# Last stage of a decoder layer: a buffer for every tile of x, two weight slots in place of four during the merge, and the normalisation split differently over the engines

### What does this kernel compute?

```python
p_a = jnp.einsum('btv,vd->btd', o_a, w_br_gla)
p_b = jnp.einsum('btv,vd->btd', o_b, w_br_hgrn)
merged = jax.nn.sigmoid(mg_a) * p_a + jax.nn.sigmoid(mg_b) * p_b   # mg_a, mg_b: x @ two slices of w_in
y = jnp.einsum('btd,de->bte', merged, w_out)
z = (DEEPNORM_ALPHA * x + y).astype(f32)
mu = jnp.mean(z, axis=-1, keepdims=True)
zc = z - mu
var = jnp.mean(zc * zc, axis=-1, keepdims=True)
out = zc * lax.rsqrt(var + NORM_EPS) * ln_g.astype(f32) + ln_b.astype(f32)
```

### Which lines change?

All 17 tiles of x get a buffer of their own, and six buffers `yt` hold what is stored. The buffers lie where `wu` and `onT` were. Tiles 0 to 3 are fetched during the merge into what was weight slots 2 and 3, tiles 4 and 5 after the item group `dc` 6, and tiles 6 to 16 after the last item; no load of x waits for a store. The merge keeps two weight slots: the weights of `dc` + 2 are asked for when `dc` is done. In the normalisation VectorE makes (z - mean) * g in one instruction from `xt` into `yt`, and ScalarE then multiplies `yt` by 1/std; before, ScalarE made z * (1/std) - mean * (1/std), and VectorE had a small product for that offset and a full-width product with g.

```diff
--- before.py
+++ after.py
@@ -191,12 +191,17 @@
     sqj = sb.alloc("sqj", [128, D], BF16)
     zs = [sb.alloc(f"zs{i}", [128, 1], F32) for i in range(4)]
     nm = [sb.alloc(f"nm{i}", [128, 1], F32) for i in range(4)]
+    rs2 = [sb.alloc(f"rs2{i}", [128, 1], F32) for i in range(4)]
     vs2 = [sb.alloc(f"vs2{i}", [128, 1], F32) for i in range(4)]
-    rs2 = [sb.alloc(f"rs2{i}", [128, 2], F32) for i in range(4)]
     assert sb.cur <= nc.sbuf_top
     wu0 = wu[0][:]
+
+    sb.cur = (nc.sbuf_base + 63) // 64 * 64 + 8 * TT * 2
+    xt = [sb.alloc(f"xt{i}", [128, D], F32) for i in range(8, 17)]
+    yt = [sb.alloc(f"yt{i}", [128, D], F32) for i in range(6)]
     sb.cur = (nc.sbuf_base + 63) // 64 * 64 + 8 * TT * 2 + 16 * TT * 2
-    xt = [sb.alloc(f"xt{i}", [128, D], F32) for i in range(8)]
+    xw = [sb.alloc(f"xt{i}", [128, D], F32) for i in (4, 5, 6, 7, 0, 1, 2, 3)]
+    xt = xw[4:] + xw[:4] + xt
 
     sigs = {}
 
@@ -223,10 +228,10 @@
     ld_kr, ld_vr = sig("ld_kr"), sig("ld_vr")
     st_fin = sig("st_fin")
     kd_dma = [sig(f"kd_dma{i}") for i in range(2)]
-    ld_fw = [sig(f"ld_fw{i}") for i in range(4)]
+    ld_fw = [sig(f"ld_fw{i}") for i in range(2)]
     ld_wo, ld_lng, ld_lnb = sig("ld_wo"), sig("ld_lng"), sig("ld_lnb")
-    ld_xt = [sig(f"ld_xt{i}") for i in range(8)]
-    st_y = [sig(f"st_y{i}") for i in range(8)]
+    ld_xt = [sig(f"ld_xt{i}") for i in range(17)]
+    st_y = [sig(f"st_y{i}") for i in range(6)]
 
     const_pool, const_dve, lb_act = sig("const_pool"), sig("const_dve"), sig("lb_act")
 
@@ -301,22 +306,24 @@
         e.wait_ge(on_dve.s, on_dve.at(31, 1))
         e.dma_start(out=lng[:], in_=lng_d).then_inc(ld_lng.s, ld_lng.up(by=16))
         e.dma_start(out=lnb[:], in_=lnb_d).then_inc(ld_lnb.s, ld_lnb.up(by=16))
-        e.wait_ge(f1_done.s, f1_done.at(last_of[5], 3))
+
+        e.wait_ge(fill_done.s, fill_done.at("v", 31, 1))
         for ti in range(4):
             sp_x(e, ti)
+        e.wait_ge(f1_done.s, f1_done.at(last_of[6], 3))
+        for ti in range(4, 6):
+            sp_x(e, ti)
         e.wait_ge(f1_done.s, f1_done.at(len(items) - 1, 3))
-        for ti in range(4, 7):
+        for ti in range(6, ntile):
             sp_x(e, ti)
         for ti in range(ntile):
-            if ti + 7 < ntile:
-                sp_x(e, ti + 7)
             r0 = ti * 128
             m = min(128, TT - r0)
             e.wait_ge(y_pool.s, y_pool.at(ti))
-            e.dma_start(out=y_d[r0:r0 + m, :], in_=xt[ti % 8][0:m, :]).then_inc(
-                st_y[ti % 8].s, st_y[ti % 8].up(ti, by=16))
-        for i in range(8):
-            e.wait_ge(st_y[i].s, st_y[i].at(ntile - 1 - (ntile - 1 - i) % 8))
+            e.dma_start(out=y_d[r0:r0 + m, :], in_=yt[ti % 6][0:m, :]).then_inc(
+                st_y[ti % 6].s, st_y[ti % 6].up(ti, by=16))
+        for i in range(6):
+            e.wait_ge(st_y[i].s, st_y[i].at(ntile - 1 - (ntile - 1 - i) % 6))
 
     def sp_keys(e, st, h):
 
@@ -350,12 +357,9 @@
         e.dma_start(out=vrow[:], in_=s_v[p][r:r + 4, :]).then_inc(ld_vr.s, ld_vr.up(k, by=16))
 
     def sp_x(e, ti):
-        r0 = ti * 128
-        m = min(128, TT - r0)
-        if ti >= 8:
-            e.wait_ge(st_y[ti % 8].s, st_y[ti % 8].at(ti - 8))
-        e.dma_start(out=xt[ti % 8][0:m, :], in_=xtok_d[r0:r0 + m, :]).then_inc(
-            ld_xt[ti % 8].s, ld_xt[ti % 8].up(ti, by=16))
+        m = min(128, TT - ti * 128)
+        e.dma_start(out=xt[ti][0:m, :], in_=xtok_d[ti * 128:ti * 128 + m, :]).then_inc(
+            ld_xt[ti].s, ld_xt[ti].up(ti, by=16))
 
 
     def pool_program(e):
@@ -397,10 +401,6 @@
             elif st is not None and st.b < 2:
                 e.wait_ge(fill_done.s, fill_done.at("v", 27, 1))
                 pool_fw(e, st.b)
-            elif st is None:
-                e.wait_ge(fill_done.s, fill_done.at("v", 31, 1))
-                pool_fw(e, 2)
-                pool_fw(e, 3)
             if p is not None:
                 for h in range(p.nh):
                     pool_conv(e, p, h)
@@ -434,10 +434,10 @@
             e.wait_ge(mrg_dve.s, mrg_dve.at(k, 1))
             e.tensor_tensor(mT[:, dc, t0:t0 + n], m1[k % 2][:, 0:n], thb[k % 2][:, 0:n], op=ALU.add).then_inc(
                 mt_pool.s, mt_pool.up(k))
-            if k in last_of and items[k][0] < 4:
+            if k in last_of and dc < 6:
 
                 e.wait_ge(f1_done.s, f1_done.at(k, 3))
-                pool_fw(e, items[k][0] + 4)
+                pool_fw(e, dc + 2)
             if k == last_of[2]:
                 for i in range(2):
                     e.wait_ge(st_S0[i].s, st_S0[i].at(30 + i))
@@ -448,9 +448,9 @@
         e.wait_ge(ld_lnb.s, ld_lnb.at())
         for ti in range(ntile):
             m = min(128, TT - ti * 128)
-            x = xt[ti % 8]
-            e.wait_ge(ln_dve.s, ln_dve.at(ti, "g"))
-            e.tensor_tensor(x[0:m, :], x[0:m, :], lnb[0:m, :], op=ALU.add).then_inc(y_pool.s, y_pool.up(ti))
+            y = yt[ti % 6]
+            e.wait_ge(norm_act.s, norm_act.at(ti, "x"))
+            e.tensor_tensor(y[0:m, :], y[0:m, :], lnb[0:m, :], op=ALU.add).then_inc(y_pool.s, y_pool.up(ti))
 
     def pool_t1(e, p):
         for j in range(2):
@@ -464,8 +464,8 @@
             ld_w[u % 2][j].s, ld_w[u % 2][j].up(u, by=16))
 
     def pool_fw(e, dc):
-        i = dc % 4
-        e.dma_start(out=wu[i // 2][:, (i % 2) * 4096:(i % 2 + 1) * 4096], in_=fw_d[dc]).then_inc(
+        i = dc % 2
+        e.dma_start(out=wu[0][:, i * 4096:(i + 1) * 4096], in_=fw_d[dc]).then_inc(
             ld_fw[i].s, ld_fw[i].up(dc, by=16))
 
     def pool_ebl(e, st, h):
@@ -803,7 +803,7 @@
         for k, (dc, b) in enumerate(items):
             t0, n = tb[b], tb[b + 1] - tb[b]
             if b == 0:
-                e.wait_ge(ld_fw[dc % 4].s, ld_fw[dc % 4].at(dc))
+                e.wait_ge(ld_fw[dc % 2].s, ld_fw[dc % 2].at(dc))
             for i in range(4):
 
                 if k == 0 and i < 2:
@@ -824,7 +824,7 @@
                 elif k == 4 and i == 0:
                     pe_sample_ssq(e, 7)
                 w0 = (dc % 2) * 4096 + i * 1024
-                w = wu[(dc % 4) // 2]
+                w = wu[0]
                 if i < 2:
                     bank = pe_bank(e, ("mg", k, i), th_act, k, i)
                 else:
@@ -931,30 +931,24 @@
         act_merge(e)
         for ti in range(ntile):
             m = min(128, TT - ti * 128)
-            x = xt[ti % 8]
             r = rs2[ti % 4]
             e.wait_ge(ln_dve.s, ln_dve.at(ti, "mean"))
 
             if ti > 0:
                 e.wait_ge(norm_act.s, norm_act.at(ti - 1, "sq"))
-            e.activation(out=sqj[0:m, :], in_=x[0:m, :], func=AF.Square, bias=nm[ti % 4][0:m, :],
+            e.activation(out=sqj[0:m, :], in_=xt[ti][0:m, :], func=AF.Square, bias=nm[ti % 4][0:m, :],
                          accum_out=vs2[ti % 4][0:m, :]).then_inc(norm_act.s, norm_act.up(ti, "sq"))
             e.wait_ge(norm_act.s, norm_act.at(ti, "sq"))
-            e.activation(out=r[0:m, 0:1], in_=vs2[ti % 4][0:m, :], func=AF.Ln, scale=1.0 / D,
+            e.activation(out=r[0:m, :], in_=vs2[ti % 4][0:m, :], func=AF.Ln, scale=1.0 / D,
                          bias=eps2[0:m, :]).then_inc(norm_act.s, norm_act.up(ti, "ln"))
             e.wait_ge(norm_act.s, norm_act.at(ti, "ln"))
-            e.activation(out=r[0:m, 0:1], in_=r[0:m, 0:1], func=AF.Exp, scale=-0.5).then_inc(
+            e.activation(out=r[0:m, :], in_=r[0:m, :], func=AF.Exp, scale=-0.5).then_inc(
                 norm_act.s, norm_act.up(ti, "rstd"))
-            if ti > 0:
-                act_normed(e, ti - 1)
-        act_normed(e, ntile - 1)
-
-    def act_normed(e, ti):
-        m = min(128, TT - ti * 128)
-        x, r = xt[ti % 8], rs2[ti % 4]
-        e.wait_ge(ln_dve.s, ln_dve.at(ti, "shift"))
-        e.activation(out=x[0:m, :], in_=x[0:m, :], func=AF.Identity, scale=r[0:m, 0:1], bias=r[0:m, 1:2]).then_inc(
-            norm_act.s, norm_act.up(ti, "x"))
+            e.wait_ge(norm_act.s, norm_act.at(ti, "rstd"))
+            e.wait_ge(ln_dve.s, ln_dve.at(ti, "g"))
+            y = yt[ti % 6]
+            e.activation(out=y[0:m, :], in_=y[0:m, :], func=AF.Copy, scale=r[0:m, :]).then_inc(
+                norm_act.s, norm_act.up(ti, "x"))
 
     def act_ga(e, b):
         t0, n = (b * BLK, BLK) if b < 4 else (T, NS)
@@ -1352,35 +1346,24 @@
         e.wait_ge(ld_lng.s, ld_lng.at())
         for ti in range(ntile):
             m = min(128, TT - ti * 128)
-            x = xt[ti % 8]
+            x, y = xt[ti], yt[ti % 6]
             q = ti % 4
-            e.wait_ge(ld_xt[ti % 8].s, ld_xt[ti % 8].at(ti))
+            e.wait_ge(ld_xt[ti].s, ld_xt[ti].at(ti))
             e.wait_ge(f2_done.s, f2_done.at(ti))
             e.scalar_tensor_tensor(x[0:m, :], (O, X)[ti % 2][0:m, :], 0.5 / ALPHA, x[0:m, :], op0=ALU.mult,
                                    op1=ALU.add, accum_out=zs[q][0:m, :]).then_inc(z_dve.s, z_dve.up(ti))
             e.wait_ge(z_dve.s, z_dve.at(ti))
+
+            if ti >= 4:
```

(27 more changed lines are left out.)

### What does the profiler show before the change?

How to read it: one execution, slowest core, us unless ns; L and a number is a source line. 1 busy time by engine, 2 the same in 40 slices (tenths; PEclk the granted TensorE clock), 3 DMA queues, 4 the chain that set the end, 5 groups by cost and what they waited for, 6 DMA issues and landing times.

```text
span 946.1 us, 17832 instructions; the slowest of 8 cores (933.0 to 946.1 us)
## 1 busy us (share of the span) xinstructions
PE 836.9 (88%) x5716; PEld 475.8 (50%) x5716; DVE 489.6 (52%) x954; ACT 466.9 (49%) x752; POOL 367.2 (39%) x365
## 2 busy tenths in 40 slices
PE   3879998988999998988998898878999999999991
PEld 0435655554555654555554454544555555555430
DVE  1235566666655777677676766672211222113874
ACT  2445546565553777566667655643311111113873
POOL 4012433433343455554555454452122212111654
PEclk9989999999999999999999998979999999999995
DMA  9961532632733442441434353161142510202455
GB/s 115 164 92 57 127 97 74 131 94 73 151 96 95 107 102 68 110 99 56 121 88 113 63 123 80 57 133 63 46 91 38 107 34 1 89 1 89 157 180 203
DMA packets 53177, 89.57 MB, mean 95 GB/s; under 512 B 30448, under 2 KB 35776, under 8 KB 51936
## 3 DMA queue, kind: packets, MB, share of 16 engines
q1 hardware_dynamic: 42384, 59.00, 20.8%
q0 software_dynamic: 10704, 29.44, 18.9%
HBM read 85.18 MB, written 26.28 MB: 118 GB/s over the span
## 4 chain that ended last, share of the span: by engine, by line
PE 66%; DMA 9%; ACT 8%; DVE 7%; issue 6%; POOL 1%; SPq 1%; POOLq 0%; DVEq 0%; ACTq 0%
PE R L625 24%; PE R L841 24%; PE R L637 7%; DMA y<-xt 5%; DMA kd<-keT 3%; DVE g L1218 2%; PE X L667 2%; ACT L883 1%; DMA xT<-xb 1%; DVE P L1212 1%; PE R L651 1%; PE O L682 1%; PE R L742 1%; ACT g L983 1%; DVE S L1291 1%
## 5 line engine op out<-in xcount | busy, mean ns | idle before, releaser
L625 PE MATMUL R<-xT,wu 128*128 128x512 bf16 x1280 | 309.4, 391 | 2.3 <-DVE QI L1175 2.3
L625 PEld LDWEIGHTS R<-xT,wu 128*128 128x128 bf16 x1280 | 123.9, 100 | 141.9 <-issue 19.8
L841 PE MATMUL R<-xT,wu 128*128 128x413 bf16 (+1 forms) x640 | 124.1, 348 | 6.3 <-DVE m L1344 4.0
L637 PE MATMUL R<-wu,xT 128*128 128x256 bf16 x1024 | 123.0, 276 | 1.4
L482 POOL TENSOR_TENSOR Sbf<-P,EbL 128x512 bf16<-128x512 f32 x64 | 65.7, 1036 | 140.2 <-DVE P L1212 140.2
L841 PE MATMUL R<-onT,wu 128*128 128x413 bf16 (+1 forms) x640 | 118.8, 339 | 0.0
L435 POOL TENSOR_TENSOR mT<-m,thb 128x413 bf16<-128x413 f32 (+1 forms) x40 | 42.2, 1055 | 174.4 <-DVE thb L1348 174.4
L637 PEld LDWEIGHTS R<-wu,xT 128*128 128x128 bf16 x1024 | 97.7, 99 | 17.9 <-issue 5.4
L458 POOL TENSOR_TENSOR G<-G,rst 128x512 f32<-128x512 f32 x64 | 79.8, 1268 | 50.1 <-ACT rst L1012 48.4
L1344 DVE SCALAR_TENSOR_TENSOR m<-tha,R 128x413 f32<-128x413 bf16 (+1 forms) x40 | 23.4, 585 | 141.1 <-PE R L841 137.3
L970 ACT ACTIVATE G<-R 128x512 f32<-128x512 f32 x64 | 38.2, 597 | 113.3 <-PE R L625 83.1
(11 more groups left out here) (144 smaller groups left out, 1138.0 us busy)
## 6 DMA issues: line engine op xcount, KB each, us to landing
S<-s SPq DMA_DIRECT2D x32, 512.0 KB, 3.8
s<-S SPq DMA_DIRECT2D x32, 512.0 KB, 2.7
wu<-wh POOLq DMA_DIRECT2D x16, 512.0 KB, 5.9
wu<-fw POOLq DMA_DIRECT2D x8, 1024.0 KB, 9.0
xt<-xtok SPq DMA_DIRECT2D x16, 512.0 KB, 4.3
y<-xt SPq DMA_DIRECT2D x16, 512.0 KB, 4.9
wu<-wg POOLq DMA_DIRECT2D x12, 512.0 KB, 12.2
xT<-xb POOLq DMA_DIRECT2D x4, 1024.0 KB, 31.2
```

The costliest lines, as they stand in the source:

```text
L625: mm = e.matmul(bank, lhsT=wu[st.slot][:, col:col + 128], rhs=xT[:, c, st.t0:st.t0 + BLK], start=(c == 0), stop=(c == 7))
L637: mm = e.matmul(bank[:, j * 256:(j + 1) * 256], lhsT=xT[:, c, t0:t0 + 128], rhs=wu[st.slot][:, st.wv + c * 256:st.wv + (c + 1) * 256], sta ...
L841: mm = e.matmul(bank[:, 0:n], lhsT=w[:, w0 + c * 128:w0 + (c + 1) * 128], rhs=rhs, start=(c == 0), stop=(c == 7))
```

### How long did it take before?

| what | value |
|---|---|
| time, 2 runs | 943.25 and 1024.44 us, median 983.85 us |
| the profiled execution | 947.7 us, span of its slowest core (core 5) 946.1 us |
| spans of the 8 cores | 933.0 to 946.1 us |
| busy on core 5 | PE 836.9 us (88%), DVE 489.6 (52%), ACT 466.9 (49%), POOL 367.2 (39%) |
| chain that ended last | PE 66%, DMA 9%, ACT 8%, DVE 7%, issue 6% |
| stores y<-xt | 16 of 512.0 KB, median 4.9 us from issue to landing |
| loads xt<-xtok | 16 of 512.0 KB, median 4.3 us |

### Did it help?

Change in run time: +1.1%.

The kernel became slower, by little: the ratio of its time to that of the kernel before is 1.011, 95% interval 1.007 to 1.015. Its median is 956.41 us (13 runs). The median of the kernel before, 957.46 us over 12 runs, holds disturbed runs which the ratio leaves out, so the two medians can't be set against each other.

The account below looks back on a forecast made before the run. TensorE was taken to bound merge and last stage: 922.6 (its last matmul) + 5.4 (weights' wait) + 11.4 (tail) = 939.4 us of span against 946.1, about 6.5 us less, so 938 us, range 931 to 948.

Parts of the forecast that it names:

- a store round set the end before: Last stage from about 880 us: store landing (4.76 us), next load's issue (0.33 us) and next store form the chain; the change removes it.
- the 58.7 forecast: Last stage: TensorE needs 3.45 us a tile, about 59 us for 17 tiles, done near 922.6 us.
- 11.4 were counted: After the last matmul: 1.6 us VectorE, 3.4 ScalarE, 2.4 GpSimd, some 4 store and close, 11.4 us in sum.
- the tiles would then follow TensorE: Last stage: VectorE, ScalarE and GpSimd each need less per tile than TensorE's 3.45 us, so TensorE sets the pace.
- the weights' wait costs 5.4 us once: Merge: group 2's weights, asked for one item before they are needed, make TensorE stand still about 5.4 us, once.
- The way named for a slower end: Last stage: ScalarE's strictly ordered passes and VectorE's three-operand pass at about 4 us a tile, 9 us more, 947 us and above.

### Why was the prediction wrong?

It forecast 938 us, slightly faster, from a span of 939.4 us: 5.4 us lost in the merge, about 12 us won in the last stage. Measured was a ratio of 1.011 (1.007 to 1.015) and a median of 956.41 us, outside its range of 931 to 948 us.

**The main cause.** The regrouping of the normalisation costs 10 us. GpSimd's add of b and VectorE's full-width product, both with two operands in SBUF, keep each other out: the product takes 1.28 us alone and 3.17 us when it starts just behind an add of 2.35 us. Before, the product was the last step ahead of the add, and the ring from add to add took 3.59 us (the add 2.36, the rest of the product 1.09, the hand-over 0.14). The change puts ScalarE's scaling of 1.15 us between them, and the ring takes 4.82 us (2.35 + 1.09 + 1.15 and two hand-overs of 0.23 together) against TensorE's 3.45. With the normalisation alone put back as it was, the changed kernel took 0.999 of the time of the kernel before, and its last stage 77.0 us in place of 87.0. With GpSimd's add left out, the stage took 66.6 us and every product 1.28 us. With the add held back until the next tile's product was done, and nothing else changed, adds came 3.59 us apart again, and the time was 0.9976 of that of the kernel before (0.9951 to 1.0001). The Trainium skill, page "SBUF — State Buffer", section "Who interferes with whom", says that a VectorE instruction with two inputs in SBUF contends with a GpSimd instruction that reads SBUF, and that "Issue order, not op shape, decides who blocks." The trace of the changed kernel agrees on both points: the product that began at 889.71, ahead of the add beside it, took 1.28 us and the add 3.43, the one that began at 903.09, 0.27 us behind an add, took 3.17.

**That a store round set the end before: right, but overvalued.** The loads of x no longer wait behind stores, and no wait for x is left. With the old normalisation this took the last stage from 83.1 to 77.0 us, 6 us, where about 12 were counted. TensorE then ran through in 59.0 us, near the 58.7 forecast, but 18.1 us passed behind its last matmul where 11.4 were counted. The ring of product and add at 3.59 us a tile, which already set the pace of the first eleven tiles of the kernel before, falls some 2.2 us behind 3.45 in 16 tiles (an estimate from these two). The rest we put down to the old order, in which a tile's product comes two tiles after its sum: with the new one and the add held back, 13.6 us passed there on the two cores that kept a clock of 1.00.

**That the tiles would then follow TensorE: the step that failed.** The prediction compared 1.22 + 1.65 us of VectorE, about 3.3 us of ScalarE and 2.36 us of GpSimd, each by itself, with 3.45 us. The busy times of two engines that exclude each other have to be added: 1.28 + 2.35 is 3.63 us, already above 3.45. And the 1.65 us was itself a mean over products from 1.23 us, with no add beside them, up to 2.08 us, started under an add. Above all, the ring was missing from the account: a product that waits for an add, a scaling that waits for the product and an add that waits for the scaling. The stage was put at 70.1 us (58.7 of TensorE and 11.4 behind it) and took 87.0 (69.6 and 17.4); with the add left out, it took 66.6 (59.0 and 7.6).

**That the weights' wait costs 5.4 us once: right in kind, a little small.** TensorE waited 4.6 to 7.0 us, by core, and its next 16 matmuls took 4.46 us in place of 2.98 at a granted clock of 0.66 on average, with 0.50 at its lowest. With two slots alone the kernel before took 1.0075 of its time (1.0047 to 1.0103), about 7 us; the merge grew by 5 us in the changed kernel (240.6 to 245.9) and by 7 (to 247.9) with the slots alone.

**The way named for a slower end** was a pace of about 4 us from ScalarE's strict order and the three-operand pass. The pace did rise, to 4.82 us, but neither is the reason: with the add left out both are unchanged and keep up with TensorE.

Step by step, as ratios to the kernel before: two slots take it to 1.0075, the buffers of x bring it to 0.999, the regrouping takes it to 1.011. The steps lead to the total by construction, so this is no test of them.

**What stays open.** What first brings the product under an add, at the sixth tile, is read from the trace alone. ScalarE's scalings start at 885.38, 888.49 and 891.82 us, 3.11 and 3.33 us apart, the products at 886.19, 889.71 and 893.16, so the adds, which follow the scalings, catch up with the products. The fourth add is ready just after the fifth product has started (889.78 and 889.71), has to stand behind it and ends only at 893.21. The sixth product starts at 893.16, under that add; the fifth add follows at 893.18 and ends at 895.52, and the product ends 1.09 us later. Margins of some hundredths of a us decide here. The same pattern stands on all eight cores (mean product 2593 to 2596 ns), but no run moved that start by itself.

### What carries over to other kernels?

Before VectorE's and GpSimd's times are compared one by one with a bottleneck, look at whether both have two operands in SBUF; if so, add them (1.28 + 2.35 us here), and look at the shortest and the longest of a group beside its mean, since a spread of 1.23 to 2.08 us in equal instructions is waiting and not work. Keep a third engine out of the ring between two such instructions (3.59 us a tile without it, 4.82 with it), or order them by a wait: holding the add back until the next product was done made the changed kernel 1.3% faster, though not clearly faster than the kernel before. And when a round of transfers is taken off the chain, ask first which ring stands behind it, for that one sets what is won.

### What did the runs show beyond that?

- In the profiled execution with the add held back, cores 4 and 5 had a granted clock of 0.81 for nearly the whole last stage, between TensorE's two levels (1.00 is 2.4 GHz, 0.50 is 1.2 GHz), though TensorE had been busy without a gap before; the median of the matmuls was 437 ns there against 379, and a tile took TensorE 4.20 us. Cores 0 to 3 had 0.81 for 15.1 us of that stage. Cores 6 and 7 had 1.00 in it, with the same wait, but 0.81 for some 67 us between 22 and 97 us of their spans, where that wait plays no part. So nothing here ties the 0.81 to the added wait; what sets it off stays open.
- The sum of z and x (one operand in PSUM, one in SBUF) took 1.23 us when it started 0.68 us behind a running add (the kernel after, at 881.13 us, the add from 880.45 to 882.81) and 1.21 us with none beside it (at 901.35 us). The clash showed only where VectorE had two operands in SBUF.
- The 11 loads of x asked for at once moved up to 431 GB/s between 870 and 905 us, and the ten full ones took a median of 8.2 us to land, against 4.3 us in the kernel before, and nothing waited for them.
